# Three moves on TensorE: mem's sum of squares one tile later, the second block's first norm one tile later, one turn earlier ahead of the router

### Which function is being tuned?

```python
h = rmsnorm(x, attn_norm_g)                      # first block, 512 tokens
mem_h = rmsnorm(mem, mem_norm_g)                 # 256 memory tokens
mem_k, mem_v = split(mem_h @ w_mem_kv)
o_mem = memory_attention(rmsnorm(q_c), rmsnorm(k_c), mem_v)
...
h = rmsnorm(x, ffn_norm_g)                       # router and experts
lg, le = h @ w_router_group + b, h @ w_router_expert + b
...
h = rmsnorm_2(x, norm_mix_g_2)                   # second block
proj = h @ w_in_2                                # ux, ug, q2, k2, v2, gl, ga
```

### Which lines change?

Three edits in the list of steps and on TensorE:

1. `mem_sum` moves from behind pair 1's tiles to between cq 0 and ck 0 among the tiles of pair 2, for TensorE, ScalarE and VectorE alike, and TensorE's filler product ahead of it goes.
2. TensorE issues the sum of norm 2 behind ux 3 instead of ux 2. The other engines' order stays.
3. The turn (1, 0) is issued ahead of the last router pair, with (0, 0), and not behind the logits. The number of jobs stays; those between get the next bank.

```diff
-    late = {0: ["mem_acc"], 1: ["mem_sum"], 2: [("decay", 0)], ...
+    late = {0: ["mem_acc"], 2: [("decay", 0)], ...
...
                 for f in fills[i]:
+                    if f == ("ck", 0):
+                        step("mem_sum")
                     tile(*f)
...
     job("turn_h", 0, 0)
+    job("turn_h", 1, 0)
     step("router", KD // 2 - 1)
     job("row_sums")
     job("turn_logits")
     for t in range(TT):
         for half in range(2):
-            if (t, half) != (0, 0):
+            if (t, half) not in ((0, 0), (1, 0)):
                 job("turn_h", t, half)
             step("rows_h", t, half)
...
                 elif kind == "mem_sum":
                     pe.wait_ge(std_done, 1)
-                    spin(ps_[:, 7, :], 1)
                     pe.wait_ge(mem_acc, 1)
...
                     project(*arg)
-                    if pending and arg in (("ux", 2), ("up", 1), ("pg", 1)):
+                    if pending and arg in (("ux", 3), ("up", 1), ("pg", 1)):
                         norm_sum(pending.pop())
```

More of the change, by code:

```diff
@@ L95, in plan @@
              ["gla_out", 1]]
-    late = {0: ["mem_acc"], 1: ["mem_sum"], 2: [("decay", 0)], 4: [("decay", 1)], 5: [("decay_sum", 0)], 6: [("decay_qk", 0)], 7: [("decay_mul", 0)],
+    late = {0: ["mem_acc"], 2: [("decay", 0)], 4: [("decay", 1)], 5: [("decay_sum", 0)], 6: [("decay_qk", 0)], 7: [("decay_mul", 0)],
             8: [("turn_keys", 0), ("intra", 0), ("decay_sum", 1)], 9: [("chunk_state", 0)], 10: [("decay_qk", 1), ("decay_mul", 1)], 11: [("gla_sum", 0), ("gla_row", 0), ("turn_keys", 1), ("intra", 1)],
```

### Where does the old version spend its time?

One profiled execution on the slowest core, in us unless ns is written; L12 is line 12 of the kernel. 1 busy time (PEld: TensorE's weight loads), 2 busy tenths in 40 slices (PEclk: granted clock), 3 DMA queues, 4 the chain that ended last, 5 costly groups with the idle time before them and its releaser, 6 DMA issues.

```text
span 1722.7 us, 19948 instructions
## 1 busy us (share of the span) xinstructions
PE 1685.4 (98%) x8096; PEld 1174.1 (68%) x8096; DVE 698.4 (41%) x1116; ACT 602.8 (35%) x778; POOL 580.3 (34%) x280
## 2 busy tenths in 40 slices
PE   8999999999999999999999999999999999999998
PEld 5777775445444553447788877777788888888885
DVE  6766525433343334358651033333354421212145
ACT  5664535001101100024751255554334432323233
POOL 2331235022202201014344435554454444444342
PEclk9999999999999999999999999999999999999998
DMA  6221265999999999973212111112242222222301
GB/s 217 74 74 50 80 263 191 421 404 422 421 421 421 421 421 420 422 286 118 98 50 98 49 50 50 49 50 98 98 147 98 98 98 98 98 98 98 131 16 49
DMA packets 79068, 312.89 MB, mean 182 GB/s; under 512 B 3168, under 2 KB 6528, under 8 KB 54272
## 3 DMA queue, kind: packets, MB, share of 16 engines
q1 hardware_dynamic: 78416, 310.00, 46.0%
q0 software_dynamic: 272, 1.05, 0.2%
q10 hardware_dynamic: 288, 0.52, 0.1%
HBM read 307.37 MB, written 4.19 MB: 181 GB/s over the span
## 4 chain that ended last, share of the span: by engine, by line
PE 89%; DVE 5%; ACT 3%; issue 1%; POOL 1%; DMA 0%; POOLq 0%; DVEq 0%; SPq 0%; ACTq 0%
PE ps L929 43%; PE ps L1318 13%; PE ps L981 7%; PE ps L1342 7%; PE ps L1271 4%; PE ps L927 3%; PE ps L1468 2%; PE ps L1287 2%; PE ps L1288 1%; PE ps L1453 1%; PE ps L1511 1%; PE ps L964 1%; PE ps L1435 1%; DVE sb_xT L2396 1%; DVE sb_h_low L2113 1%
## 5 line engine op out<-in xcount | busy, mean ns | idle before, releaser
L852 POOL TENSOR_TENSOR sb_w_parts<-sb_slot,sb_w_parts 128x2048 fp32r<-128x2048 f32 x59 | 274.8, 4659 | 378.8 <-ACT sb_w_parts L1561 378.8
L929 PE MATMUL ps<-sb_h_high,sb_w_parts 128*128 128x512 f32 x1120 | 268.3, 392 | 0.0
L929 PEld LDWEIGHTS ps<-sb_h_high,sb_w_parts 128*128 128x128 f32 x1120 | 210.1, 188 | 47.0 <-issue 3.1
L1561 ACT ACTIVATE sb_w_parts<-sb_slot 128x2048 fp32r<-128x2048 f32 x59 | 112.8, 1914 | 195.7 <-PE ps L929 186.8
L1318 PE MATMUL ps<-sb_slot,sb_hT 128*64 128x512 f32 x768 | 171.1, 594 | 0.0
L929 PE MATMUL ps<-sb_hidden_high,sb_w_parts 128*128 128x512 f32 x704 | 165.0, 389 | 0.0
L929 PEld LDWEIGHTS ps<-sb_hidden_high,sb_w_parts 128*128 128x128 f32 x704 | 132.1, 188 | 27.5
L929 PE MATMUL ps<-sb_h_low,sb_w_parts 128*128 128x512 f32 x560 | 138.0, 389 | 0.0
L816 POOL TENSOR_TENSOR sb_tile_parts<-sb_slot,sb_tile_parts 128x1024 fp32r<-128x1024 f32 x32 | 78.3, 2449 | 176.3 <-ACT sb_tile_parts L1561 176.1
L1318 PEld LDWEIGHTS ps<-sb_slot,sb_hT 128*64 128x64 f32 x768 | 53.5, 137 | 106.2 <-issue 106.2
L838 POOL TENSOR_SCALAR sb_chosen<-sb_cst,sb_small 128x256 fp32r<-128x256 f32 x28 | 25.3, 921 | 295.6 <-PE ps L1271 295.6
(11 more groups left out here) (342 smaller groups left out, 2681.4 us busy)
## 6 DMA issues: line engine op xcount, KB each, us to landing
sb_slot<-w_up SPq DMA_DIRECT2D x24, 2048.0 KB, 15.3
sb_slot<-w_gate SPq DMA_DIRECT2D x24, 2048.0 KB, 14.8
sb_slot<-w_down SPq DMA_DIRECT2D x21, 2048.0 KB, 15.2
sb_slot<-w_in SPq DMA_DIRECT2D x14, 2048.0 KB, 7.9
sb_R<-w_down SPq DMA_DIRECT2D x11, 2048.0 KB, 15.7
sb_slot<-tiles SPq DMA_DIRECT2D x32, 512.0 KB, 3.3
sb_R<-w_gate SPq DMA_DIRECT2D x8, 2048.0 KB, 14.3
sb_R<-w_up SPq DMA_DIRECT2D x8, 2048.0 KB, 15.7
```

Of the source, the lines that this page charges most:

```text
L852: nc.gpsimd.tensor_tensor(low, raw_part(g), high.bitcast(F32), ALU.subtract).then_inc(w_low, 1)
L929: ins = nc.tensor.matmul(o, w[:, k, at:at + P], h[:, k, :], start=first, stop=last)
L1561: return nc.scalar.activation(dst, src, f, **kw)
```

### What were the times without the change?

| | us |
|---|---|
| median of 3 runs | 1722.41 |
| lowest and highest run | 1721.56, 1722.51 |
| the profiled execution | 1724.52 |
| its span | 1722.70 |
| TensorE busy in it | 1685.4 (98%) |
| VectorE, ScalarE, GpSimd busy | 698.4, 602.8, 580.3 |
| mean granted clock of TensorE | 0.995 |

### What did the forecast say?

TensorE was taken as the bound, 89% of the chain, so edits count where it waits. The three edits cost 2.8 + 4.0 + 1.1 = 7.9 us, taking 1722.41 to 1730.3 us; the 8-in-10 range was 1727.2 to 1733.8.

### Did it help?

Run time went up by 0.63%.

| | before | changed |
|---|---|---|
| median of 5 runs each, us | 1722.41 | 1735.04 |
| lowest and highest run, us | 1721.56, 1724.50 | 1730.64, 1735.87 |
| the profiled execution, us | 1724.52 | 1735.41 |
| its span, us | 1722.7 | 1733.6 |
| TensorE busy, us | 1685.4 | 1690.6 |

The changed kernel is slower: ratio 1.0063, 95% interval 1.0052 to 1.0074, or +10.9 us (9.0 to 12.7). The direction is the one that was forecast. By the ratio on 1722.41 the time is 1733.3, inside the range; the median of the five runs lies 1.2 us above its upper end. The forecast of 1730.3 was 3 us short by the ratio and 4.7 by the medians.

The account below looks back on a forecast made before the run.

Parts of the forecast that it names:

- What a wait is worth is read from what ends it: At all three edited places: removed TensorE idle counts only if on the chain; full counting, 1718.4, had chance 0.04.
- Edit 1, +2.8: Mem's sum behind cq0's tile: ScalarE's and VectorE's later order delays cv0's second pass by 2.8 us.
- The hold-up: VectorE's L2221 at pair 2 waits for GpSimd's ck0 subtraction; without that, +1.5 instead of +2.8 us.
- Edit 2, +4.0: Norm 2's sum behind ux3: root, weight copy and low part follow late, so ux4's second pass starts 4.0 us later.
- The two waits: Around ux4's first pass: TensorE idles 2.6 us for ScalarE's high part and 2.9 for GpSimd's low part.
- VectorE's chain alone: Behind norm 2's root: reciprocal and every ux eviction shift equally, so TensorE's ux6 can't make the 4.0 us good.
- Edit 3, +1.1: Early turn of (1,0): (3,0) waits for bank 5 until ScalarE's second copy, ple products start 1.1 us later.
- The three terms together, 7.9: Sum of the three moves' costs over the whole kernel: 2.8 + 4.0 + 1.1 = 7.9 us.
- The clock: New TensorE idles at gk0, cv0, ux4 and (3,0) may drop its clock, 1.7 us lost each; not in the sum.
- a rival with 0.26: One or two clock drops behind the new TensorE idles: 1732.0 or 1733.7, chance 0.26.
- the 1.24 us at 788 cost no clock: Argument against clock drops: TensorE's 1.24 us idle ahead of norm 2's sum showed no lower clock in products behind.
- a drop on ux4's first pass would be hidden: At ux4: lower TensorE clock during the first pass is covered by the wait behind it.

Follow-up runs that it names:

- the subtraction in halves: Kernel before with only mem's sum moved and its filler gone, plus GpSimd's low part of ck0's weights cut into two instructions: 1.0011, +1.9 us.
- the run with the copy ahead: Kernel before with only norm 2's sum moved behind ux3, plus ScalarE's weight copy for ux4 and ux5 ahead of norm 2's root: 1.0027.
- the order that frees it: Kernel before with only the turn of (1,0) moved early, plus ScalarE copying (1,0) right behind (0,0), ahead of (0,1): 0.9996.
- edit 2 alone: Kernel before with only norm 2's sum moved behind ux3 on TensorE: 1.0027, +4.7 us.
- edit 1 alone: Kernel before with only mem's sum of squares moved behind cq0's tile, without the filler: 1.0023, +4.0 us, median 1726.78 of 12 runs.
- The run with the waits filled: Changed kernel with TensorE filler products at mem's sum's old place and ahead of ux4's first and second pass: 1.0033, five runs between 1728.62 and 1729.58.

### Why was the prediction right, and where it was short?

- **What a wait is worth is read from what ends it.** Held at all three places: at the first two 3.54 us of filler and wait went, and nothing came back; at the third, four transposes went into the wait, and the time grew.
- **Edit 1, +2.8.** Measured 2.59, twice. The walk holds on VectorE, ScalarE and GpSimd at every time that it gives. Predicted and measured start, the latter less 1.17: VectorE's 128x2 operation 66.0 and 65.97, its end 67.4 and 67.25, table load 68.7 and 68.62, reciprocal 70.6 and 70.42, square 73.1 and 72.94, GpSimd 79.6 and 79.46, cv0's second pass 82.1 and 81.89. The hold-up was predicted to be worth 1.3 us of it (2.8 against 1.5); with the subtraction in halves edit 1 costs 1.45, so it is worth 1.14. TensorE's side is where it missed: without the filler TensorE is early at pair 1's values, waits 1.45 us for VectorE's L2215, and its clock falls. So it comes late itself to gk0, where a wait of 1.5 us was forecast and 0.3 measured; with the clock held up by fillers it is 1.3. At cv0 2.1 were forecast, and 1.7 measured in both.
- **Edit 2, +4.0.** Measured 3.89 up to ux4's second pass. The two waits were predicted at 2.6 and 2.9, and are 2.77 and 2.36. That VectorE's chain alone would have kept the price was argued; the run with the copy ahead shows it.
- **Edit 3, +1.1.** Measured 1.33: the turns behind the wait took 0.93 us up to the first product, 0.76 were assumed. The cause, bank 5 held by ScalarE's second copy, is shown by the order that frees it. The three terms together, 7.9, came out at 7.81, closer than each alone, since they missed in both directions.
- **The clock, mis-sized.** This is the step that failed: the sum put the clock at nothing, and the profiled execution lost 0.60 + 1.54 = 2.1 us by it. It stood as a rival with 0.26, one or two drops at 1.7 each, against it "the 1.24 us at 788 cost no clock". It had to be in the sum: three of five runs of the changed kernel are at a mean clock of 0.993, and 1735.0 to 1735.9 us; the two at 0.995 are 1730.6 and 1732.2. That a drop on ux4's first pass would be hidden was right (edit 2 alone), but it can also fall on the second, and did. Of the three new low stretches only this one, at 808 us, lies at an idle that the prediction lists. That at 61 us stands behind a wait at pair 1's values that it didn't foresee, and that at 163 us at a place that the change doesn't touch; edit 1 alone lost its clock at 270 us too. So it is partly luck that the range, with its two drops at the listed idles, still holds the ratio's time. The run with the waits filled, 1729.3, is where 1730.3 belongs.

### What carries over to other kernels?

When a step moves for one engine's sake, list what each other engine has queued behind its own share of it; here the copy, the reciprocal and the eviction behind a root cost one to three times the wait that was removed (2.59 for 2.30, 3.89 for 1.24). Look for the origin of a wait before going around it: a GpSimd instruction of 5 us, cut in eight, was worth 1.7 us where the move cost 3.9. And a new wait of TensorE can cost its clock too, not its length alone; a filler product that looks idle may be there for that, though here the removal of one such product alone was not clear of noise (1.0007).

### What did the runs show of the hardware?

- A filler product in an idle stretch can be worth more than its own time: 7.4 us of products added in waits of the changed kernel made it some 5 us faster.
- The low clock does not follow the local wait alone. A wait of 1.10 us ahead of the router pair left the clock at full speed in the kernel before (263 us), and in a run of edit 1 alone (268 us) the same wait was followed by 0.66 over 10 us; a wait of 0.78 us at 159 us was followed by full speed before, and the same wait, at 163 us, by 0.72 over 6 us in the changed kernel. What decides it was not settled.
- VectorE's additions of two SBUF operands are held up by GpSimd as its small operations are: with the subtraction in eighths, three additions took 1.14 to 1.22 us instead of 0.69.
